# Grouping full-tile products among half-tile units, and the cross-attention output in two banks, in an encoder block on eight cores

## What was changed

Only the order of the work and some banks change. On TensorE the transposes of the row factors move from q0 to q1, next to `head_stat(0)`, and go to another bank. Both q transposes stand together after gf0, and `head_stat(1)` stands after gf1. The product of the memory sums stands ahead of `values(3)`. The transpose of ya0 follows all of ya1. Two columns of the second memory keys stand ahead of the transposes of out0 and out1. The cross-attention output goes into two banks by head parity, one copied by ScalarE and the other by VectorE. VectorE makes the low part of v's weights before the norm, starts k's rotation before it takes the row factors, and takes q0 and q1 after all of `head_scale(0)`. ScalarE copies gf1 before the last root of q.

```diff
-        rf_turn_bank = ps_c[:, 1, :]
+        rf_turn_bank = ps_d[:, 1, :]
-        cross_pv_bank = ps_d[LOW, 1, 0:COLS]
+        cross_pv_banks = ps_d[LOW, 1, 0:P], ps_d[LOW, 0, 0:P]
...
             head_squares(1)
+            unit_out(U["gf1"])
             head_root(1)
-            unit_out(U["gf1"])
...
             act.wait_ge(S["c_pv"], 1)
-            source = cross_pv_bank.rearrange("p (d e t) -> p d e t", e=2, t=OWN)
-            for e, rows in ((0, LOW), (1, HIGH)):
-                copy(co_own[rows, :, :], source[:, :, e, :]).then_inc(S["co_out"], 1)
+            copy(co_own[LOW, :, :], cross_pv_banks[0].rearrange("p (d t) -> p d t", t=OWN)).then_inc(S["co_out"], 1)
...
+            lo_through(FIRST["v"])
             norm_half(1)
             norm_factor(1)
             dve.wait_ge(S["chunk_used"], FIRST["k"] + 1)
             tt(kq[:, 0:2, :], ps_a[:, :, :], rf, ALU.mult).then_inc(S["k_out"], 1)
-            lo_through(FIRST["v"])
+            dve.wait_ge(S["k_out"], 1)
+            start_rotation(0)
             dve.wait_ge(S["rf_turned"], 1)
...
-            dve.wait_ge(S["k_out"], 1)
-            start_rotation(0)
             finish_rotation(0)
             q_of = kq[:, 2, :].rearrange("p (d t) -> p d t", t=OWN)
+            head_scale(0)
             take("q0", q_of[:, 0:4, :])
-            head_scale(0, between=lambda: take("q1", q_of[:, 4:8, :]))
+            take("q1", q_of[:, 4:8, :])
...
+            dve.wait_ge(S["c_pv"], 1)
+            nc.vector.tensor_copy(co_own[HIGH, :, :], cross_pv_banks[1].rearrange("p (d t) -> p d t", t=OWN))\
+                .then_inc(S["co_out"], 1)
...
-            piece(U["q0"], 0, [("own_copied", 1, 0)])
-            turn_factors()
-            piece(U["q0"], 1)
+            unit(U["q0"], [("own_copied", 1, 0)])
...
             piece(U["q1"], 0)
+            turn_factors()
             pe.wait_ge(S["n_neg_half"], 2)
-            pe.wait_ge(S["token_factor_out"], 1)
-            pe.wait_ge(S["own_factor_out"], 2)
             head_stat(0)
             piece(U["q1"], 1)
+            unit(U["gf0"])
             combine(U["q0"])
-            unit(U["gf0"])
             combine(U["q1"])
-            piece(U["gf1"], 0)
+            unit(U["gf1"])
             head_stat(1)
-            piece(U["gf1"], 1)
...
             channel_transform()
-            values(3)
+            pe.wait_ge(S["pt_even"], N_KV)
             pe.wait_ge(S["mem_summed"], D_TILES)
             nc.tensor.matmul(mem_bank, ones[:, :], mem_sum[:, :], start=True, stop=True).then_inc(S["mem_stat"], 1)
+            values(3)
...
-            unit(U["ya1"], between=lambda: turn_merged(0))
+            unit(U["ya1"])
+            turn_merged(0)
...
+            pe.wait_ge(S["memory_k"], 1)
+            memory_keys(1, range(0, LATE))
             combine(U["out0"])
             combine(U["out1"])
-
-            pe.wait_ge(S["memory_k"], 1)
-            memory_keys(1, range(0, 8))
+            memory_keys(1, range(LATE, D_TILES))
...
-                    t, s = i // 2, slice((i % 2) * OWN, (i % 2 + 1) * OWN)
-                    last = nc.tensor.matmul(cross_pv_bank[:, i * OWN:(i + 1) * OWN], memory_v[:, k, i, :], c_pt[:, k, t, s],
-                                            start=(k, i) == (0, 0), stop=(k, i) == (1, N_CROSS - 1))
+                    t, e = divmod(i, 2)
+                    last = nc.tensor.matmul(cross_pv_banks[e][:, t * OWN:(t + 1) * OWN], memory_v[:, k, i, :],
+                                            c_pt[:, k, t, e * OWN:(e + 1) * OWN], start=(k, t) == (0, 0), stop=(k, t) == (1, 1))
```

More of the change, by code:

```diff
@@ L1504, in _ @@
             pe.wait_ge(S["head_neg_half"], 1)
+            pe.wait_ge(S["token_factor_out"], 1)
+            pe.wait_ge(S["own_factor_out"], 2)
             for k in range(0, 2):
```

## The program it belongs to

```python
h = h + 0.5 * swiglu(rmsnorm(h, g_ffn1), w1_gate, w1_up, w1_down)
n = rmsnorm(h, g_mix)
q, k, v, f, gate_f, gate_a = jnp.split(n @ w_in, split_at, axis=-1)
y_f = fourier_mixer(f) @ w_fourier_branch
y_a = gqa_axial_attention(q, k, v, q_gain, k_gain, tables) @ w_attn_branch   # q, k: per-head rmsnorm, then rotary
h = h + (jax.nn.sigmoid(gate_f) * y_f + jax.nn.sigmoid(gate_a) * y_a) @ w_out
h = h + memory_cross_attention(rmsnorm(h, g_cross), rmsnorm(mem, g_mem), w_cq, w_ck, w_cv, w_co)
h = h + 0.5 * swiglu(rmsnorm(h, g_ffn2), w2_gate, w2_up, w2_down)
return rmsnorm(h, g_final)
```

## Baseline

| | us |
|---|---|
| median of 3 runs | 561.31 (561.26 to 561.37) |
| the profiled execution | 560.9 |
| its span on the slowest core | 558.8 |
| TensorE busy | 550.8 (99% of the span) |
| VectorE busy | 232.7 (42%) |
| ScalarE busy | 172.8 (31%) |
| TensorE's share of the chain that ended last | 96% |
| products of the pieces into `ps_b` in that chain | 18% |

### One profiled run, no edit

The page is one execution under the profiler, slowest core; times in us unless marked ns, Lnnn a source line. Parts: engine busy times, 40 slices in busy tenths (PEclk is TensorE's granted clock), DMA queues, the critical chain, the costliest instruction groups (busy, mean ns, idle before and its releaser), DMA issues.

```text
span 558.8 us, 7143 instructions; the slowest of 8 cores (557.9 to 558.8 us)
## 1 busy us (share of the span) xinstructions
PE 550.8 (99%) x3099; PEld 435.4 (78%) x3099; DVE 232.7 (42%) x271; ACT 172.8 (31%) x216; POOL 18.4 (3%) x29
## 2 busy tenths in 40 slices
PE   8999999999999999999999999999999999999996
PEld 7788888888888888888888888885797666877664
DVE  2857443532442543443235427668754122221111
ACT  3745322411122232321024014543485340241120
POOL 0000000000000000000000000010000900000000
PEclk9999999999999999999999999999999999999999
DMA  8967322322232232223133624268999999999992
GB/s 233 332 222 230 147 76 76 134 92 76 90 136 75 76 129 97 75 88 120 57 113 131 211 110 150 92 195 290 298 290 345 346 334 338 340 339 341 334 323 90
DMA packets 16878, 105.79 MB, mean 189 GB/s; under 512 B 2128, under 2 KB 2768, under 8 KB 5328
## 3 DMA queue, kind: packets, MB, share of 16 engines
q1 hardware_dynamic: 16128, 104.41, 55.2%
q10 hardware_dynamic: 720, 0.94, 0.5%
HBM read 105.08 MB, written 0.26 MB: 189 GB/s over the span
## 4 chain that ended last, share of the span: by engine, by line
PE 96%; DMA 2%; ACT 1%; SPq 0%; DVE 0%; issue 0%; DVEq 0%; ACTq 0%
PE ps_b L1393 18%; PE ps_a L400 7%; PE ps_a L401 7%; PE ps_a L402 7%; PE ps_b L401 6%; PE ps_b L402 6%; PE ps_b L400 6%; PE ps_d L401 4%; PE ps_d L400 4%; PE ps_d L402 4%; PE ps_c L401 4%; PE ps_c L400 4%; PE ps_c L402 4%; DMA h<-xT 2%; PE ps_a L1537 1%; PE ps_a L1645 1%
## 5 line engine op out<-in xcount | busy, mean ns | idle before, releaser
L545 ACT ACTIVATE w_hi<-raw 128x2048 fp32r<-128x2048 f32 (+1 forms) x33 | 61.1, 1856 | 73.8 <-PE ps_c L402 35.8
L868 DVE TENSOR_TENSOR w_lo<-raw,w_hi 128x2048 fp32r<-128x2048 f32 (+1 forms) x33 | 73.2, 2218 | 1.5 <-ACT w_hi L545 1.3
L400 PE MATMUL ps_a<-x_parts,w_hi 128*128 128x512 f32 x160 | 62.6, 392 | 0.0
L402 PE MATMUL ps_a<-x_parts,w_lo 128*128 128x512 f32 x160 | 62.3, 389 | 0.0
L401 PE MATMUL ps_a<-x_parts,w_hi 128*128 128x512 f32 x160 | 62.3, 389 | 0.0
L400 PE MATMUL ps_b<-x_parts,w_hi 128*128 128x512 f32 x144 | 56.0, 389 | 0.0
L401 PE MATMUL ps_b<-x_parts,w_hi 128*128 128x512 f32 x144 | 56.0, 389 | 0.0
L402 PE MATMUL ps_b<-x_parts,w_lo 128*128 128x512 f32 x144 | 56.0, 389 | 0.0
L1393 PE MATMUL ps_b<-raw,scaled 128*64 128x256 f32 (+1 forms) x448 | 48.1, 373 | 0.0
L1393 PEld LDWEIGHTS ps_b<-raw,scaled 128*64 128x64 f32 x448 | 33.2, 137 | 13.0 <-issue 0.7
L868 DVE TENSOR_TENSOR up_t<-ps_b,row_factor 128x1024 f32<-128x1024 f32 x10 | 12.2, 1224 | 67.2 <-PE ps_b L402 67.2
(11 more groups left out here) (261 smaller groups left out, 823.6 us busy)
## 6 DMA issues: line engine op xcount, KB each, us to landing
raw<-stream SPq DMA_DIRECT2D x89, 1024.0 KB, 11.2
raw<-stream SPq DMA_DIRECT2D x4, 768.0 KB, 5.4
first_raw<-stream SPq DMA_DIRECT2D x3, 768.0 KB, 12.4
h<-xT SPq DMA_DIRECT2D x3, 512.0 KB, 13.7
mem<-memT SPq DMA_DIRECT2D x1, 1024.0 KB, 17.6
raw<-stream SPq DMA_DIRECT2D x2, 512.0 KB, 31.9
h<-xT SPq DMA_DIRECT2D x2, 256.0 KB, 5.1
first_raw<-stream SPq DMA_DIRECT2D x1, 384.0 KB, 6.6
```

Of the source, the lines that this page charges most:

```text
L400: nc.tensor.matmul(out, a[0], b[0], start=start, stop=False)
L402: return nc.tensor.matmul(out, a[1], b[0], start=False, stop=stop)
L545: return nc.scalar.activation(out, in_, ACT.Copy, scale=scale)
L868: return nc.vector.tensor_tensor(out, a, b, op)
```

## A guess before measuring

TensorE was taken to bound the kernel. Savings of 2.1 us against a stall of about 1.9 us summed to about 0.2 us less: 561.1 us, range 560.2 to 562.2 us.

## Timing with the edit

The edit hardly moved the run time (+0.24%).

The changed kernel takes 562.64 us (median of 16 runs) against 561.14 us for the kernel before (16 runs on the same chips). The ratio is 1.0024, with a 95% interval of 1.0017 to 1.0031: slower by about 1.4 us. One of the 16 runs of each kernel fell into a second, slower state of the chip (616.77 and 648.45 us) and is left out of the ratio. The prediction was 561.1 us with a range up to 562.2 us, so the time lies outside the range.

What follows compares the result with a forecast made beforehand.

Steps and rivals of the forecast that it cites:

- a stall of about 1.9 us: TensorE at the second q transpose, reached near 393.2 us, waits for VectorE's take of the first until about 395.1 us.
- the other savings: Fewer tile changes, memory keys covering a wait, and cross-attention copies on two engines: together 2.1 us.
- The price of a change of tile: On TensorE, one change costs about 0.15 us, a full-tile excursion inside a run of 64-column pieces 0.30 us.
- three such products taken out: Among the q and gate units, three full-tile excursions removed from runs of pieces: 0.9 us saved.
- about 0.2 us less: Whole kernel: the sum of savings and stall, called no change that matters; within 0.2% had chance 0.68.
- The second half: Memory and cross-attention stretch gives 1.2 us back: memory sums 0.3, ya1 0.3, keys about 0.3, output copies about 0.28.
- The other side: Late q scaling delays ScalarE's q and h copies; transposes between v products wait another microsecond or more: 562.8 us; slower, 0.13.

## Looking back

### Why the prediction was wrong

**The main cause.** The change makes TensorE wait 1.80 us for VectorE between the two q transposes, and behind that wait the granted clock falls to 1.2 GHz on some of the eight cores. On such a core the next unit of products, gf1, takes 5.20 us and not 3.60 us (two cores of the profiled execution), and the span of cores with a lower mean clock is 560.1 us where the others have 558.4 us (medians over 15 runs). The metric takes the slowest core, so a fall on one is enough. With the same wait filled by two unused products the clock stayed up and the kernel took 561.12 us, level with the 561.18 us of the kernel before; with the wait removed by a second bank it took 559.19 us.

**The step that failed.** The prediction's sum priced the stall by its length alone: "a stall of about 1.9 us", after which the q stretch ends about 1 us later, and the other savings make up for it, to 561.1 us. It had no term for what an idle TensorE does to its own clock. That term is 1.6 us (5.20 less 3.60) on a core that it hits. It accounts for the 1.4 us by which the changed kernel is slower, as with the wait filled the kernel was level with the one before. The profile before gave a reason to doubt: behind the first 15 us no wait of TensorE was over 0.7 us on any core, and the mean clock was 0.998 or more, so no row showed that a wait of 1.9 us in the middle of the kernel would leave it there.

The Trainium skill bears on this, in "TensorE: Matmul & The Clock Gate", Part 1, "What's actually happening": the clock is gated to one of two rates by how busy the array has lately been, and the monitor runs freely, not in step with the kernel. By that rule cores with the same wait may differ. The trace agrees: core 0 and core 4 both idled for 1.80 us of a 2.90 us stretch, and one kept 1.00 while the other went to 0.54, the mean of the next 3.10 us. That the state of the monitor is what sets the two cores apart is not shown by any run here.

**The stall itself was right.** It came from the shared bank and the order on VectorE: the copy of the transposed q0 stands behind three scaling steps of 1.23 us, which wait for ScalarE's last step. Forecast were about 1.9 us of wait and the end of the copy near 395.1 us; measured were 1.80 us and 394.76 us.

**The price of a change of tile was about right.** The prediction put a full-tile product between 64-column pieces at 0.30 us beyond its own time, 0.15 us each way. In the changed kernel a run of 48 products of 64 columns without a break took 5.33 us, that is 1.88 + 2 x 1.73. With a second bank the four transposes of q together took 0.59 us: 0.37 us as for two behind a piece, and 0.22 us for two more. Without the wait the q stretch (from the start of q0 to the v products) shrank from 19.0 to 18.2 us, where 0.9 us had been forecast for three such products taken out. On a core whose clock stayed up the stretch grew by 1.2 us (forecast: about 1), and the median span of these cores was 558.4 us against 558.5 before: the forecast of "about 0.2 us less" nearly held for those cores and for no run as a whole.

**The second half was right, slightly low.** For the product of the memory sums, ya1, the keys and the two banks of the cross-attention output together, 1.2 us were forecast. With these alone the kernel took 559.72 us against 561.18, about 1.4 us less. From the last piece of ga1 to co0 the chain went from 43.9 to 42.6 us. The q stretch had been put some 0.2 us too short and this half some 0.2 us too low. That 561.12 us with the wait filled falls on the forecast 561.1 is in part luck, as the two misses cancel.

**The other side.** The way to a slower kernel had been named as ScalarE's late copies of q and h, at 562.8 us. The time is near what was measured, the reason is not. TensorE's wait for those copies was 0.4 us, and from the first v product to the first product of q and k it took 16.8 us against 16.7 before. Both were the same with the wait filled, where the kernel was level with the one before, and with the second bank, where it was 2.0 us faster. The wait belongs to the new place of `head_stat(1)`, right ahead of the v products, and costs 0.1 us.

### What to carry to other kernels

Before two short products are put side by side to save a change of tile, look at what they share: here two transposes in one bank turned a saving of 0.8 us into a wait of 1.8 us, and a second bank gave the saving back. When a change opens a wait of this length on a TensorE that was dense until then, price it twice, once by its length and once, as a risk, by the work behind it at half the clock (1.6 us here); a time that is the slowest of eight cores takes the worst of them. A wait filled with unused products tells the two apart in one run.

### What the runs showed of the hardware

A single wait of 1.80 us, the only one over 1 us since the first 15 us, was followed by a fall of the granted clock from 1.00 to 0.50 on three of the eight cores of the profiled execution, and by none on the other five. By the mean clocks it was so on 51 of 120 core executions. Other waits were not followed by a fall. With the second half of the change alone, TensorE of one core waited 1.7 us for VectorE up to 11.9 us after the start, and the granted clock was 1.00 in the 4 us behind it; what sets this wait apart from the later one is open. And around the one of 0.7 us ahead of co0 in the kernel before it was 1.00, as the wait and two stretches of its slowest core show:

```profile
PE ps_b L1393 <- ACT co_own L545: 0.7, 1, 0.7
```

```profile
490.00:491.50 1.50, 0.76 (x11) 1.00 1.00 339
491.50:495.00 3.50, 3.33 (x27) 1.00 1.02 346
```

The change between 64-column and 128-column tiles costs about 0.15 us each way: 16 products of 64 columns took 1.88 us behind 128-column ones and 1.73 us behind their like, and two transposes took 0.37 us behind 64-column products and 0.22 us behind other transposes. A run of 48 products paid it once at its start (5.33 us). A run of 96 that followed 64-column products took 10.36 us, six times 1.73, and paid nothing there.
